# Key and value columns of six blocks first, mean squares by TensorE, and a new order of the mixer's work

**Profiler page.** The page is one execution under the profiler, slowest core; times in us unless marked ns, Lnnn a source line. Parts: engine busy times, 40 slices in busy tenths (PEclk is TensorE's granted clock), DMA queues, the critical chain, the costliest instruction groups (busy, mean ns, idle before and its releaser), DMA issues.

```text
span 2028.6 us, 30166 instructions; the slowest of 8 cores (1997.7 to 2028.6 us)
## 1 busy us (share of the span) xinstructions
PE 1374.3 (68%) x8044; PEld 604.6 (30%) x8044; DVE 1289.8 (64%) x2435; ACT 1061.8 (52%) x1881; POOL 402.6 (20%) x388
## 2 busy tenths in 40 slices
PE   0058787878835473567787745777777278895898
PEld 0013333333313131222333322333333123342343
DVE  4446665766665676666989857788998678332122
ACT  0213333333256467667685676776857769324432
POOL 1000001010012332223343222333322224000000
PEclk9969988999857585788999867998999599997899
DMA  9408877777358986588769744566896257563244
GB/s 159 87 21 109 112 102 94 136 128 132 63 136 140 169 162 117 104 151 154 153 148 212 153 79 86 133 143 141 168 209 149 60 115 150 156 199 108 88 146 146
DMA packets 430997, 264.57 MB, mean 130 GB/s; under 512 B 363440, under 2 KB 397232, under 8 KB 429104
## 3 DMA queue, kind: packets, MB, share of 16 engines
q1 hardware_dynamic: 406912, 202.86, 46.8%
q0 software_dynamic: 19312, 43.00, 14.3%
q10 hardware_dynamic: 4608, 16.78, 3.5%
HBM read 209.08 MB, written 35.65 MB: 121 GB/s over the span
## 4 chain that ended last, share of the span: by engine, by line
PE 29%; DVE 26%; DMA 16%; ACT 14%; issue 12%; SPq 2%; DVEq 1%; ACTq 0%; POOL 0%; POOLq 0%
PE ps L367 29%; DMA s_BIGB<-s_BIGB 11%; ACT s_BIGB L587 11%; DVE s_BIGB L789 10%; DVE s_BIGB L974 6%; ACT L587 2%; DVE s_BIGA L789 2%; DVE s_BIGB L798 2%; DVE s_BIGA L793 2%; DVE s_st L804 1%; DMA s_BIGB<-xr 1%; DMA s_BIGB<-pos 1%; SPq L1182 1%; DMA out<-s_BIGA 1%; DMA s_BIGA<-s_BIGB 1%
## 5 line engine op out<-in xcount | busy, mean ns | idle before, releaser
L587 ACT ACTIVATE s_BIGB<-ps 128x512 f32<-128x512 f32 (+4 forms) x1105 | 681.8, 689 | 328.0 <-PE ps L367 201.6
L367 PE MATMUL ps<-s_BIGA 128*128 128x512 bf16 (+1 forms) x2688 | 645.6, 393 | 45.2 <-DVE s_BIGA L793 23.1
L974 DVE TENSOR_TENSOR_SCAN s_BIGB<-s_BIGB 128x257 bf16<-128x257 f32 (+1 forms) x576 | 408.4, 752 | 249.6 <-ACT s_BIGB L587 232.6
L367 PE MATMUL ps<-s_BIGA,s_BIGB 128*128 128x512 bf16 x1472 | 376.7, 415 | 205.0 <-DVE s_BIGA L793 119.3
L1111 POOL TENSOR_TENSOR s_BIGB<-s_BIGB 128x512 bf16<-128x512 bf16 (+1 forms) x288 | 347.2, 1206 | 796.1 <-ACT s_BIGB L587 795.9
L789 DVE TENSOR_TENSOR s_BIGB<-s_BIGB 128x512 bf16<-128x512 bf16 (+3 forms) x678 | 384.4, 606 | 5.6
L367 PEld LDWEIGHTS ps<-s_BIGA 128*128 128x128 bf16 x2688 | 255.7, 101 | 346.6 <-issue 88.6
L367 PEld LDWEIGHTS ps<-s_BIGA,s_BIGB 128*128 128x128 bf16 x1472 | 148.7, 104 | 402.4 <-issue 268.7
L367 PE MATMUL ps<-s_BIGB,s_VV 128*64 128x128 bf16 x2176 | 129.6, 244 | 157.7 <-DMA s_BIGB<-s_BIGB 115.4
L367 PE MATMUL ps<-s_KT,s_sqT 64*128 64x512 bf16 (+1 forms) x576 | 122.4, 416 | 141.8 <-ACT s_BIGB L587 132.6
L789 DVE TENSOR_TENSOR s_BIGB<-ps,s_BIGB 128x256 f32<-128x256 f32 (+2 forms) x176 | 89.2, 541 | 178.5 <-PE ps L367 172.0
(11 more groups left out here) (72 smaller groups left out, 769.7 us busy)
## 6 DMA issues: line engine op xcount, KB each, us to landing
s_BIGA<-wbf SPq DMA_DIRECT2D x184, 512.0 KB, 4.0
wbf<-wsrc POOLq DMA_DIRECT2D x52, 512.0 KB, 7.4
s_BIGB<-xr ACTq DMA_DIRECT2D x32, 512.0 KB, 4.3
s_BIGB<-xt POOLq DMA_DIRECT2D x16, 512.0 KB, 9.7
s_BIGA<-xt SPq DMA_DIRECT2D x32, 256.0 KB, 5.1
out<-s_BIGA SPq DMA_DIRECT2D x32, 256.0 KB, 3.6
s_BIGA<-win POOLq DMA_DIRECT2D x7, 1024.0 KB, 38.1
s_BIGB<-s_BIGB SPq DMA_TRANSPOSE x320, 3.5
```

Source lines behind the costliest of these rows:

```text
L367: return pe.matmul(out, lhsT, rhs, start=start, stop=stop, skip_group_check=True)
L587: t_.up(act.activation(out=out, in_=in_, func=func, **kw), *name)
L974: t_.up(dve.tensor_tensor_scan(out=RUN[u % 2][:, hh, 0:n + 1], data0=o[:, 0, hh, 0:n + 1], data1=o[:, 1, hh, 0:n + 1], initial=first, op0= ...
```

**Timings so far.**

| | before |
|---|---|
| time, median of three | 2014.66 us |
| the profiled execution's own time | 2030.12 us |
| its span on the slowest core (core 3) | 2028.6 us |
| spans of the eight cores | 1997.7 to 2028.6 us |
| granted TensorE clock of the eight cores | 0.861 to 0.872 |
| TensorE busy | 1374.3 us (68%) |
| VectorE busy | 1289.8 us (64%) |
| ScalarE busy | 1061.8 us (52%) |
| GpSimd busy | 402.6 us (20%) |
| row loads `xr` | 32, of 512 KB |

**Task.**

```python
h = rms_norm(x, g_mix)                       # needs mean(x*x) of every token
proj = h @ w_in
rq, rk, rv, rg, sq, sk, sv = split(proj)     # seven groups of 512 columns
rq = rotary(rq, positions); rk = rotary(rk, positions) * RET_DK ** -0.5
ro = chunkwise_retention(rq, rk, rv)         # 128-token chunks, a running state
ro = rms_norm(ro, ret_gn_g) * silu(rg)
sq = rms_norm(sq, sb_q_g); sk = rms_norm(sk, sb_k_g)     # per head
so = stick_breaking_attention(sq, sk, sv)
x = x + concat(ro, so) @ w_out
x = x + cross_attention(x, mem)              # 256 memory tokens
x = x + squared_relu_mlp(x)
```

**Modification.** A token's mean square no longer comes from row loads. ScalarE squares the transposed tokens of two blocks (128x2048) into a new tile, and TensorE sums them with 16 matmuls against a column of ones (`ms`), into the same turn of five banks. Norm factors are worked out for two blocks at a time rather than four. The sk and sv products of the first six blocks come ahead of all others, and the weight groups are loaded in that order. From block 6 on, the key norm `skn` of an even block stands behind the next block's rk, rv and `sc`, and that of an odd block behind `rq`. The rotation table's first half is built ahead, the second half in single steps, two for each of the blocks 2 to 12. The small position loads are issued first.

```diff
+EARLY = 6
...
 def mixer_order():
 
-    order = [('trig', 0), ('trigs', 0), ('trig', 1), ('trigs', 1)] + [('st', b) for b in range(4)] + [('stn', 0)]
+    order = [('st', 0), ('ms', 0), ('trig', 0), ('trigs', 0), ('stn', 0)]
+    for b in range(EARLY):
+        order += [('sk', b), ('sv', b)]
+        if b % 2 == 0 and b + 2 < EARLY:
+            order += [('st', b // 2 + 1), ('ms', b // 2 + 1), ('stn', b // 2 + 1)]
+        order.append(('skn', b))
+    step = 0
     for b in range(NB):
         c = b - 1 - b % 2
-        order += [('rk', b), ('rv', b)]
-        if b + 4 < NB:
-            order.append(('st', b + 4))
-        if own(b):
+        ahead = b // 2 + 1
+        if not own(b):
+            if EARLY <= 2 * ahead < NB:
+                order.append(('st', ahead))
+            order += [('rk', b), ('rv', b)]
+            if c > 0:
+                order += [('rgm', c), ('sqn', c)]
+            if b >= EARLY:
+                order += [('sk', b), ('sv', b)]
+            if EARLY <= 2 * ahead < NB:
+                order.append(('ms', ahead))
+            if b:
+                order.append(('kv', b - 1))
+        else:
+            order += [('rk', b), ('rv', b)]
             if c > 0:
                 order.append(('sc', c))
-        elif c > 0:
-            order += [('rgm', c), ('sqn', c)]
-        order += [('sk', b), ('sv', b)]
-        if own(b) and c > 0:
-            order.append(('u', c))
-        order.append(('skn', b))
-        if b:
-            order.append(('kv', b - 1))
-        if own(b):
+            if b >= EARLY:
+                order += [('skn', b - 1), ('sk', b), ('sv', b)]
+            if EARLY <= 2 * ahead < NB:
+                order.append(('stn', ahead))
+            if c > 0:
+                order.append(('u', c))
+            order += [('kv', b - 1), ('rq', b)]
+            if b >= EARLY:
+                order.append(('skn', b))
             if c > 0:
                 order.append(('un', c))
-            order += [('rq', b), ('rg', b), ('sq', b), ('rgn', b)]
+            order += [('rg', b), ('sq', b), ('rgn', b)]
             if c > 2:
                 order.append(('post', c - 2))
-        if b % 4 == 3 and b + 1 < NB:
-            order.append(('stn', (b + 1) // 4))
+        if 2 <= b < 13:
+            order += [('trig2', step), ('trig2', step + 1)]
+            step += 2
+        elif b == 13:
+            order.append(('trigs', 1))
     order += [('rgm', 31), ('sqn', 31), ('sc', 31), ('u', 31), ('un', 31), ('post', 29), ('post', 31)]
...
-    XR = cut.f32(1024)
+    SQX = cut.bf(2048).rearrange("p (k t) -> p k t", k=8)
...
+    LATE = [VV[:, 4 * i:4 * i + 4, :].rearrange("p a n -> p (a n)").bitcast(F32) for i in range(2)]
+    ANGLES = [[a.rearrange("p (b d) -> p b d", b=16) for a in pair] for pair in ((RT4, SQ2), LATE)]
...
-    jobs = [it for it in order if it[0] in GROUPS]
+    jobs = [it for it in order if it[0] in GROUPS or it[0] == 'ms']
...
-        pe.wait_ge(const_in, 16 * 7)
+        pe.wait_ge(const_in, 16 * 5)
+        pe.wait_ge(pool_done, at['init'])
...
+            elif kind == 'ms':
+                pe.wait_ge(act_done, at['st', b])
+                last = before[kind, b]
+                if last:
+                    pe.wait_ge(act_done if last[0] == 'sv' else dve_done, at[('free',) + last])
+                for blk in range(2):
+                    for kc in range(8):
+                        ins = mm(bank(bank_of[kind, b])[:, blk:blk + 1], SQX[:, kc, blk * 128:(blk + 1) * 128], ones[:, 0:1], blk == 0 and kc == 0, kc == 7)
+                t_.up(ins, 'ms', b)
...
-        act.dma_start(out=XR, in_=xrd[0:128, :]).then_inc(xr_in, 16)
-        act.wait_ge(const_in, 16 * 7)
         act.wait_ge(pool_done, at['init'])
         for kind, b in order:
             if kind == 'st':
-                act.wait_ge(xr_in, 16 * (b + 1))
-                f(XR, XR, AF.Square, 'st', b, accum_out=col(SS + b))
-                if b + 1 < NB:
-                    own_wait()
-                    act.dma_start(out=XR, in_=xrd[(b + 1) * 128:(b + 2) * 128, :]).then_inc(xr_in, 16)
+                act.wait_ge(xt_in[b % 3], 16 * (b // 3 + 1))
+                if b:
+                    act.wait_ge(pe_done, at['ms', b - 1])
+                f(SQX, XTB[b % 3], AF.Square, 'st', b)
             elif kind == 'stn':
-                own_wait()
-                f(col(LNV, 4), col(SS + 4 * b, 4), AF.Ln, bias=EPS, scale=1.0 / 1024)
-                own_wait()
-                f(col(RSTD + 4 * b, 4), col(LNV, 4), AF.Exp, scale=-0.5)
-                f(col(RSQ + 4 * b, 4), col(LNV, 4), AF.Exp, 'stn', b, scale=-1.0)
+                act.wait_ge(dve_done, at['em', b])
+                own_wait()
+                f(col(LNV, 2), col(M1 + 2 * b, 2), AF.Ln)
+                own_wait()
+                f(col(RSTD + 2 * b, 2), col(LNV, 2), AF.Exp, scale=-0.5)
+                f(col(RSQ + 2 * b, 2), col(LNV, 2), AF.Exp, 'stn', b, scale=-1.0)
+                own_wait()
+                f(col(NRSTD + 2 * b, 2), col(RSTD + 2 * b, 2), AF.Copy, 'nr', b, scale=-1.0)
...
-        def angles(m):
-            ANG = RT4.rearrange("p (b d) -> p b d", b=16)
-            A2 = SQ2.rearrange("p (b d) -> p b d", b=16)
+        def angle(m, k):
+
+            ANG, A2 = ANGLES[m]
+            dst = SIN[m] if k < 11 else COS[m]
+            shift = 0.0 if k < 11 else float(np.pi / 2)
+            step = k if k < 11 else k - 10
             own_wait()
-            tt(ANG, posf[:, 16 * m:16 * m + 16].unsqueeze(2).to_broadcast([128, 16, 64]), invf.unsqueeze(1).to_broadcast([128, 16, 64]), ALU.mult)
-            for dst, shift in ((SIN[m], 0.0), (COS[m], float(np.pi / 2))):
-                KI = dst.bitcast(I32)
-                own_wait()
+            if step == 0:
+                tt(ANG, posf[:, 16 * m:16 * m + 16].unsqueeze(2).to_broadcast([128, 16, 64]), invf.unsqueeze(1).to_broadcast([128, 16, 64]), ALU.mult)
+            elif step == 1:
                 ts(A2, ANG, shift, ALU.add, s2=1.0 / TWO_PI, op1=ALU.mult)
...
-        dve.wait_ge(const_in, 16 * 7)
         dve.wait_ge(pool_done, at['init'])
+        dve.wait_ge(pos_in, 16 * 2)
         cp(posf, posi)
-        stt(gprod[:, 0:4], gcols[:, G_SQ:G_SQ + 4], 0.125, gcols[:, G_SK:G_SK + 4], ALU.mult, ALU.mult)
-        stt(gprod[:, 4:12], gcols[:, G_XQ:G_XQ + 8], 1.0 / 16, gcols[:, G_XK:G_XK + 8], ALU.mult, ALU.mult)
         for kind, b in order:
             if kind in GROUPS and (b == 0 or b == 1 and kind in ('rq', 'rg', 'sq')):
                 scaled_weights(GROUPS[kind])
             if kind == 'trig':
-                angles(b)
-            elif kind == 'stn':
-                dve.wait_ge(act_done, at['st', 4 * b + 3])
-                ts(col(M1 + 4 * b, 4), col(SS + 4 * b, 4), 1.0 / 1024, ALU.mult, s2=EPS, op1=ALU.add)
-                own_wait()
-                ts(col(EM + 4 * b, 4), col(M1 + 4 * b, 4), EPS, ALU.mult, 'em', b)
-                dve.wait_ge(act_done, at['stn', b])
-                ts(col(NRSTD + 4 * b, 4), col(RSTD + 4 * b, 4), -1.0, ALU.mult, 'nr', b)
+                for k in range(21):
+                    angle(0, k)
+                dve.wait_ge(const_in, 16 * 5)
+                stt(gprod[:, 0:4], gcols[:, G_SQ:G_SQ + 4], 0.125, gcols[:, G_SK:G_SK + 4], ALU.mult, ALU.mult)
+                stt(gprod[:, 4:12], gcols[:, G_XQ:G_XQ + 8], 1.0 / 16, gcols[:, G_XK:G_XK + 8], ALU.mult, ALU.mult)
+            elif kind == 'trig2' and b < 21:
+                angle(1, b)
+            elif kind == 'ms':
+                dve.wait_ge(pe_done, at['ms', b])
+                ts(col(M1 + 2 * b, 2), bank(bank_of['ms', b])[:, 0:2], 1.0 / 1024, ALU.mult, s2=EPS, op1=ALU.add)
+                at['free', 'ms', b] = t_.n
+                own_wait()
+                ts(col(EM + 2 * b, 2), col(M1 + 2 * b, 2), EPS, ALU.mult, 'em', b)
             elif kind == 'rk':
                 if b >= 2:
                     dve.wait_ge(pe_done, at['kv', b - 2])
@@ -887,7 +927,7 @@
                 rotary('rq', b, rqb)
             elif kind == 'rv':
                 dve.wait_ge(pe_done, at['rv', b])
-                dve.wait_ge(act_done, at['stn', b // 4])
+                dve.wait_ge(act_done, at['stn', b // 2])
...
         load_tokens(0)
+        load_group(2)
+        load_group(3)
+        load_tokens(1)
         load_group(0)
+        load_tokens(2)
         load_group(1)
-        load_group(2)
-        load_tokens(1)
-        for g in range(3, 7):
+        for g in range(4, 7):
             load_group(g)
-        load_tokens(2)
...
-        for dst, src in ((ident[:], identd), (cmask[:], cmaskd), (gcols[:], gcolsd), (tok[:], tokd), (maskg, maskgd), (invf, invfd), (posi, posd)):
+        for dst, src in ((posi, posd), (invf, invfd)):
+            sp.dma_start(out=dst, in_=src).then_inc(pos_in, 16)
+        for dst, src in ((gcols[:], gcolsd), (tok[:], tokd), (ident[:], identd), (cmask[:], cmaskd), (maskg, maskgd)):
```

(40 more changed lines are left out.)

**After the run.** Run time went up by 3.4%.

The kernel became slower: 2090.14 us median against 2022.69 us for the kernel before on the same chip, a ratio of 1.0336 (95% interval 1.025 to 1.0422). The forecast was 1950 us. In some executions the cores of one die ran at a lower granted clock and took longer; the ratios leave these out, the medians in us do not.

The account below looks back on a forecast made before the run. The mixer's start was taken as bound by VectorE and loads, its steady pairs largely by a transpose's landing. 60 us from the start plus 5 us net from the steady part gave 65 us: 1950 us, range 1908 to 1990 us.

Parts of the forecast that it names:

- The steady part gains 5 us net: Mixer's steady part: 20 us from less traffic, against matmuls and a bank wait, put at 5 us gained net.
- a pair of 28.6 us: Mixer's steady part: a pair of blocks advances in 28.6 us, with TensorE busy 82%.
- nine or ten products in the turn: Turn of five banks: with nine or ten products, odd block's sk takes the bank the postponed key norm frees.
- the strongest way to a slower kernel: That bank: TensorE stands still behind VectorE, 5 us a pair in 16 pairs, 80 us, giving 2035 us.
- 3 chances in 100: Whole kernel: chance 0.03 of slower by over 1%, against 0.91 faster by over 1% and 0.06 within 1%.
- A transpose's landing bounds a pair with 15.2 us, and less traffic shortens it: Steady part: 15.2 of 28.6 us is a transpose's landing; perhaps 1.5 us less in 13 pairs, 20 us.
- Sixteen small matmuls cost 1 us a pair: Steady part: 16 more small matmuls per pair cost about 1 us each pair.
- The start gains 60 us with two shorter pairs: Mixer's start, bound by VectorE and loads, plus the next two pairs of blocks: 60 us gained.
- the 48 us forecast up to block 1: Mixer's start: about 35 us gained by the end of block 1, and the 13.3 us row-load wait gone.
- the 12 us forecast for the two shorter pairs: The two pairs after block 1: four products less each, some 12 us together.
- near 40: Mixer's start: first projection expected near 40 us rather than 92.5 us; not all of those 52 us survive.
- The wait of 13.3 us for a row load: Mixer's start: a 13.3 us wait for a row load, counted as gone.

Follow-up runs that it names:

- both edits: Changed kernel with mean-square sums in bank 5 and key norms back directly behind their sk and sv products: 1.0105, 2041.0 us.
- the last kernel: Kernel with sums in bank 5 and early key norms, plus `un` again ahead of `rq` and `stn` at the odd block's end: 0.9956, 2021.24 us.

**Why the prediction was wrong.**

The forecast was 1950 us, a gain of 65 us; the change cost 67 us (2090.14 against 2022.69 us). The mixer ends where the sweep over the stick-breaking scores starts: that moved from 549.1 to 611.2 us (median of the cores), 62 us, and the part behind it grew by 4 us.

**The main cause is the new order of the steady part together with one more user of the banks.** The mean-square sums took a twelfth place per pair of blocks in the turn of five PSUM banks. With that the odd block's sk product falls on the bank of the even block's sk product, and the norm that frees that bank had been moved behind the next block's rk, rv and score product. TensorE stood there 1.6 to 2.9 us in each pair, 2.5 us in most, 1.9 us more behind the odd block's norm, and ran part of what followed at the lower granted clock. A pair of blocks 14 to 28 took 31.6 us instead of 25.7. With the sums in a bank outside the turn the pair took 27.9 us, with the norms early 27.7 us, with both 27.4 us: either alone gives back most of it, so it is mainly the two together. The late norms still cost something by themselves: with only the sums moved, a stop of 0.8 to 1.1 us stayed in most pairs, at the odd block's sv product, which then takes that bank. That kernel took 1.0203 times the time of the one before, against 1.0106 with only the norms early; two cores at a lower granted clock have a part in the difference. The last pair, which computes no sums for a later one and so uses eleven places, took 25.3 us before and after, with its norms late; it also lacks the square and the norm factors.

**The second cause is two smaller moves.** VectorE's rotation of rq was put ahead of the retention output's scaling, so it no longer covered ScalarE's exponential (0.89 us of waiting in each pair), and four small norm operations came ahead of ScalarE's square of the retention output (0.89 us). VectorE reaches the gate product, which frees a bank, behind both. With these undone too TensorE's stop behind it fell from 5.2 to 3.1 us, the pair from 27.4 to 24.7 us, and the kernel ran at 0.9956 (0.9923 to 0.999) of the time of the one before.

Step by step:

- *The steady part gains 5 us net.* This step failed, and it decides the outcome: twelve pairs lost 81 us. It started from a pair of 28.6 us, read from one stretch of one core, where the median of the cores is 25.8 us, and from nine or ten products in the turn, where there are eleven, and the sum is the twelfth. The bank was named as the strongest way to a slower kernel, at 5 us a pair, and that was its size or less (4.2 us a pair came back with both edits). Even so its time, 2035 us, was too low, as it kept the 60 us of the start. What failed is that a slower kernel was given 3 chances in 100, though the bank's turn follows from the order alone: counting five places back gives the product that must be finished, and VectorE's list shows how late it is. The two smaller moves were not looked at.
- *A transpose's landing bounds a pair with 15.2 us, and less traffic shortens it.* Wrong. That row of the chain is the time from issue to landing, under which TensorE worked on. Between 180 and 540 us of the kernel before, TensorE stood still for such a transpose 5.2 to 9.5 us in all on seven cores and 19.5 us on the slowest, not 15 us a pair; in the changed kernel it was 0 to 2.6 us. The row loads' traffic went (the DMA share from 0.75 to 0.57 between 300 and 400 us), and brought the changed kernel no shorter pair, since other stops came in its place.
- *Sixteen small matmuls cost 1 us a pair.* They took 0.5 to 0.6 us, and with squares and sums left out in the steady part, on top of the other two edits, the pair stayed at 27.3 against 27.4 us.
- *The start gains 60 us with two shorter pairs.* Right in direction, mis-sized: 18 us at the copy of block 4. Of the 48 us forecast up to block 1, 12 had come at the copy of block 0: the twelve early products lie ahead of it, and on the slowest core TensorE waited four times there for weights that VectorE scaled, 38 us in all, 24.6 of them while VectorE built the tables. Of the 12 us forecast for the two shorter pairs 6 came. The first projection came at 53.3 us and not near 40, because the first sum waited until 28.1 us for the mask load, and VectorE waited for that sum ahead of the tables. The wait of 13.3 us for a row load was read on one core, and the interval from block 0 to block 2 shrank by 4.8 us (44.7 to 39.9 on the slowest core of each run). Postponing half the tables gains little: built whole at the start, on top of both edits, they moved the sweep's start by only 3.3 us, since the steps lengthened the pairs that held them (29.5 against 27.4 us).

What stays open: from the start of the sweep to the end the variants took 1460 to 1469 us against 1457 us before, with no instruction of that part changed; in the last kernel this took back 11 of the 15 us that its sweep started earlier. No run isolated that. With only the sums moved, two cores with a lower granted clock took 32.8 and 30.6 us a pair, where the others took 27.7 to 28.5; that is not explained. The tables' steps and the two last moves were each tried in one combination only.

**What to carry to other kernels.**

Where buffers are used in turn, a new user of the turn, however small, changes which operation every other one waits for: count the places back for each product again, with the new number and order, before moving the operation that frees a buffer. A landing time in a chain of waits is not a wait; ask for how long the bottleneck engine stood still behind it. And an operation that seems movable may be what covers another engine's latency: look at what stands between an engine's result and the next operation that needs its answer.

**What the runs showed of the hardware.**

Stops of TensorE of 1.9 to 3 us, three in a pair of blocks, cost more than their length: in the changed kernel the granted clock over seven pairs was 0.89, and with one stop of 3.1 us in each pair it was 0.98. The number of stops alone does not set it: with one stop of 5.2 to 5.5 us in each pair it was 0.93 and 0.90, and in the kernel before, with one of 3.1 to 3.9 us, 0.95. Sixteen matmuls of 512 columns took 5.30 us behind such a stop and 3.62 us in an unbroken run. Of the 5.7 us between two pairs of those cores (31.4 against 25.7 us), 3.0 are standing still and 2.7 are longer busy time, of which the sums' own matmuls account for about 0.6.
